# Expert rows back to tokens: one full 32-bit product replaced by two passes over a rounded part and its remainder

## The chip, the core and the metric

The kernel runs on one core of a Trainium2 chip. The metric is the device time of one execution in microseconds (us); lower is better. Times are the median of three runs. The trace of one profiled execution shows what each engine did: TensorE (PE; its weight loads are PEld), VectorE (DVE), ScalarE (ACT), GpSimd (POOL), and SyncE (SP), whose queue issues nearly all DMA transfers.

## What is computed

One layer of a hybrid diffusion backbone over 384 tokens (128 of a prompt, 256 of a sample) with 1024 features: modulated norm, one input projection, two chunked scans (SSD and gated delta), an output projection with a gated residual, then a mixture of 32 experts with top-2 choice inside the best of four groups, and a last norm. The change touches the experts alone:

```
for grp in range(N_EXPERT_GROUPS):
    a = jnp.einsum('td,edf->tef', t, lp['w_gate'][sl])
    u = jnp.einsum('td,edf->tef', t, lp['w_up'][sl])
    act = jax.nn.silu(a) * u * comb[:, sl, None]
    out = out + jnp.einsum('tef,efd->td', act, lp['w_down'][sl])
x = x + gt2 * out
```

## The kernel before

The first 690 us hold everything ahead of the experts. Then 16 pairs of experts follow (`NPAIR` = 16, numbered 0 to 15). A pair has 128 slots, 64 for each of its two experts; each slot holds one token that chose that expert. Weights of a pair are 12 MB: two gate matrices (`ring_a`), two up matrices (`ring_b`) and two down matrices (`mix` and `kv`, each in two halves), 2 MB a matrix. There is one buffer for each, so a matrix of pair i + 1 is loaded when pair i has been multiplied by the one before it. SP issues these loads in the fixed order gate, up, first halves of down, second halves of down, all in one DMA queue. Ahead of each it waits for the products (`gate_mm`, `up_mm`, `down_mm`) that free the buffer.

PE runs the steps of a pair in the order in which the code is written. For pair i, inside the loop (lines 1138 to 1146):

1. `hidden_products(i, 0)`, the gate product, once both gate matrices have landed (line 1082 waits, line 1085 multiplies);
2. `hidden_products(i, 1)`, the up product, likewise from `ring_b`;
3. `spread(i - 1)` (lines 1109 to 1116): the output rows of the pair before go back to their tokens. `e_y` has 128 slots x 1024 features, `sel_t` is a matrix of zeros and ones, slots x 384 tokens. There are six products, m = 0 to 5, for two halves n of the features and three token tiles t, each 128 x 128 by 128 x 512, into the PSUM banks 7, 5, 6 in turn. Product m waits until VectorE has added the result that lay in its bank (`acc_added`), and m = 0 and m = 2 also wait for the two halves of `e_y` (`y_half`);
4. `turn_hidden(i)` and `turn_rows(i + 1)`, transposes of the activated hidden rows and of the next pair's gathered rows (lines 1092 and 1077);
5. `down_products(i)`, after ScalarE has copied the turned rows out (`at_ready`) and VectorE has done all six additions (`acc_added`).

The last pair stands outside the loop in another order: gate(15), spread(14), up(15), turn, down(15), spread(15).

VectorE does for a pair, in this order: the activation product (line 1927), `add_spread` of the pair before (line 1934, six additions into `y_acc`, shown in the trace as `x_ssd`), a copy of turned rows (line 1919), `slot_rows` (line 1937 makes `sel_t`, lines 1938 and 1940 the modulation row), and `evict` (line 1946, two halves: the down result in PSUM times the modulation row gives `e_y`). ScalarE does the SiLU of the gate (1455), the copy of turned hidden rows (1459) and one of turned input rows (1451). After the pairs, for each token tile, ScalarE squares and sums (1488), makes a reciprocal root, and VectorE scales (1985); a tile can start when the additions m = t and m = 3 + t of pair 15 are done.

In the trace `temp` holds `e_y`, `sel_t`, the turned rows and more.

Of the kernel before, what the change touches and what calls it, by code (L numbers as in the profile page):

```python
# [5 lines left out]
P = 128  # L6
# [53 lines left out]
def hybrid_step(nc, x_t, xs_t, pos_t, params, masks, w_ada, w_in, w_out, h0_ssd, s0_dn, router, final_rows, w_gate, w_up, w_down,  # L60
# [5 lines left out]
    with ctx:  # L66
# [49 lines left out]
            pass  # L116
        with nc.sbuf_tensor("sel_b", [P, 8, TT, 2 * CAP], fp32r) as sel_b:
            pass
        temp = sb("temp", [P, 8704])

        def carve(start, *dims):
# [87 lines left out]
        conv_out = sem("conv_out")  # L209
        tok_mm = sem("tok_mm")  # L210
        z_ready = sem("z_ready")
        na_ready = sem("na_ready")
        ln_ready = sem("ln_ready")
        log_ready = sem("log_ready")
        cum_mm = sem("cum_mm")
        cum_ready = sem("cum_ready")
        exps_ready = sem("exps_ready")
        qk_sq = sem("qk_sq")
        qk_sum = sem("qk_sum")
        qk_rs = sem("qk_rs")  # L220
# [194 lines left out]
        at_ready = sem("at_ready")  # L415
        down_mm = sem("down_mm")
        y_half = sem("y_half")
        spread_mm = sem("spread_mm")
        acc_added = sem("acc_added")
        gt2_ready = sem("gt2_ready")  # L420
# [194 lines left out]
        def _(pe):  # L615
# [52 lines left out]
            for n, (load, c, kind, i) in list(enumerate(blocks))[1:]:  # L668
                pe.wait_ge(split_ready, n + 1)
                if 3 <= n < CONV_BLOCKS + 3:  # L670
                    pe.wait_ge(conv_done, n - 2)
                elif n >= 3:
                    pe.wait_ge(block_out, n - 2 - CONV_BLOCKS)
                w_hi, w_lo = w_split[:, n % 4, 0, :, :], w_split[:, n % 4, 1, :, :]
                for k in range(KD):
                    for x, (w, h) in enumerate(((w_hi, h1_hi), (w_lo, h1_hi), (w_hi, h1_lo))):
                        last = nc.tensor.matmul(ps[:, 2 + n % 3, 0:ROW], w[:, k, :], h[:, k, :],  # L677
                                                start=(k == 0 and x == 0), stop=(k == KD - 1 and x == 2))
                last.then_inc(block_mm, 1)
                if n == 9:  # L680
                    pe.wait_ge(masks_in, 32)

                    pe.wait_ge(wab_in, 32)
                    for t in range(TT):
                        for k in range(KD):
                            at = ROW_SEGS[min(t, 1)][0] + max(t - 1, 0) * P
                            last = nc.tensor.matmul(ps[:, 5, 64 * t:64 * t + 64], h1_t[:, k, at:at + P],
                                                    w_ab[:, k, :], start=(k == 0), stop=(k == KD - 1))
                    last.then_inc(tok_mm, 1)
                if kind == "z" and i == 3:  # L690

                    pe.wait_ge(log_ready, 1)
                    half_ones = {"first64": mask("ones64")[:, 0:1].to_broadcast([P, P]), "last64": mask("ones64")[:, P - 1:P].to_broadcast([P, P])}
                    for t in range(TT):
                        for m, a, b, o in (("upper", 0, 16, 0), ("lower", 16, 32, 16), ("upper64", 32, 40, 32), ("lower64", 40, 48, 40),
                                           ("ones", 0, 32, 48), ("ones64", 32, 48, 80), ("first64", 32, 48, 96), ("last64", 32, 48, 112)):
                            last = nc.tensor.matmul(ps[:, 6, t * P + o:t * P + o + b - a], half_ones[m] if m in half_ones else mask(m), g_log[:, t, a:b], start=True, stop=True)
                    last.then_inc(cum_mm, 1)
                if kind == "z" and i:
                    norm_sum(i - 1)  # L700
# [408 lines left out]
            def spread(i):  # L1109
                for m in range(2 * TT):  # L1110
                    n, t = m // TT, m % TT
                    if m in (0, 2):
                        pe.wait_ge(y_half, i * 2 + 1 + m // 2)
                    pe.wait_ge(acc_added, i * 6 + m + 1)
                    nc.tensor.matmul(ps[:, (7, 5, 6)[m % 3], :], sel_t[:, t * P:(t + 1) * P], e_y[:, n * 512:(n + 1) * 512],  # L1115
                                     start=True, stop=True).then_inc(spread_mm, 1)

            turn_x1(0)
            select_rows()
# [62 lines left out]
        def _(act):  # L1182
# [59 lines left out]
            for n, (load, c, kind, i) in enumerate(blocks):  # L1242
# [7 lines left out]
                else:  # L1250
# [3 lines left out]
                    if i == 0:  # L1254
                        conv_silu(CONV_BLOCKS - 1)
                    elif i == 1:

                        act.wait_ge(na_ready, 1)
                        nc.scalar.preload_act_table_set("natural_log_exp_and_others")
                        nc.scalar.activation(sg[:, 2, :, :], sg[:, 1, :, :], ACT.Exp)  # L1260
                        nc.scalar.activation(g_beta, ps[:, 5, 0:192].rearrange("p (t c) -> p t c", t=TT)[:, :, 48:64], ACT.Exp, scale=-1.0)
                        link(nc.scalar.activation(sg[:, 4, 0, :], cols("a_log"), ACT.Exp))
                        nc.scalar.activation(sg[:, 3, :, :], sg[:, 2, :, :], ACT.Ln, bias=1.0).then_inc(ln_ready, 1)
                    else:
                        norm(i - 2)
                        if i == 4:
                            act.wait_ge(cum_ready, 1)
                            nc.scalar.activation(sg[:, 0, :, :], sg[:, 1, :, :], ACT.Exp)
                            nc.scalar.activation(sg[:, 2, :, 0:32], g_dt, ACT.Ln)
                            nc.scalar.activation(g_nec, cums[:, :, 32:48], ACT.Exp)  # L1270
                            nc.scalar.activation(g_tot, cums[:, :, 48:128], ACT.Exp).then_inc(exps_ready, 1)

            norm(2 * KD - 2)
            norm(2 * KD - 1)
# [190 lines left out]
            for i in range(2):  # L1465
                for n in range(2):
                    last = nc.scalar.copy(gt2_row[:, i, n * 512:(n + 1) * 512], ps[:, 4 + 2 * i + n, :])
            last.then_inc(rows_ready, 1)
            turned_hidden(0)
            turned_half(1)  # L1470
            with act.Fori(1, NPAIR - 1) as i:
                silu_of_gate(i)
                turned_hidden(i)
                turned_half(i + 1)
            silu_of_gate(NPAIR - 1)
            turned_hidden(NPAIR - 1)
            with act.If(more_than_cap(act)):
                with act.Fori(0, N_EXPERTS) as e:
                    for t in range(TT):
# [12 lines left out]
        def _(dve):  # L1492
# [68 lines left out]
            dve.wait_ge(tok_mm, 1)  # L1561
            gp = ps[:, 5, 0:192].rearrange("p (t c) -> p t c", t=TT)
            link(V.tensor_tensor(sg[:, 0, :, :], gp[:, :, 0:48], cols("gate_bias").unsqueeze(1).to_broadcast([P, TT, 48]), ALU.add))
            V.scalar_tensor_tensor(sg[:, 1, :, :], sg[:, 0, :, :], -1.0, sg[:, 0, :, :], ALU.mult, ALU.min).then_inc(na_ready, 1)
            dve.wait_ge(ln_ready, 1)
            link(V.scalar_tensor_tensor(sg[:, 5, :, :], sg[:, 0, :, :], 0.0, sg[:, 3, :, :], ALU.max, ALU.add))
            V.tensor_scalar(g_dt, sg[:, 5, :, 0:32], 1e-30, None, ALU.max)
            V.scalar_tensor_tensor(g_log, sg[:, 5, :, :], -1.0, sg[:, 4, 0:1, :].to_broadcast([P, TT, 48]), ALU.mult, ALU.mult).then_inc(log_ready, 1)
            link(V.tensor_scalar(g_beta, g_beta, 1.0, None, ALU.add))
            link(V.reciprocal(g_beta, g_beta))  # L1570
            square(2)
# [2 lines left out]
            scale(1)  # L1574
            dve.wait_ge(cum_mm, 1)
            link(V.tensor_copy(cums[:, :, :], ps[:, 6, 0:TT * P].rearrange("p (t c) -> p t c", t=TT)))
            V.tensor_tensor(sg[:, 1, :, :], cums[:, :, 48:96], cums[:, :, 0:48], ALU.subtract).then_inc(cum_ready, 1)
            square(4)
            scale(2)
            dve.wait_ge(exps_ready, 1)  # L1580
            V.tensor_tensor(g_dte, g_dt, sg[:, 0, :, 0:32], ALU.mult)
            V.tensor_tensor(g_be, g_beta, sg[:, 0, :, 32:48], ALU.mult)
            V.tensor_scalar(g_ngc, cums[:, :, 32:48], -1.0, None, ALU.mult)
# [350 lines left out]
                    V.tensor_tensor(a, a, ps[:, (7, 5, 6)[m % 3], :], ALU.add).then_inc(acc_added, 1)  # L1934

            def slot_rows(i):
                V.tensor_scalar(sel_t, iota_w, slot_info[:, i, 0:1] if isinstance(i, int) else slot_info[:, bass.ds(i, 1), 0], None, ALU.is_equal)
                V.tensor_scalar(gt2_slot, gt2_row[:, 0, :], at_pair(slot_class[:, 0, :], i), None, ALU.mult).then_inc(gt2_ready, 1)
                dve.wait_ge(gt2_ready, 2 * i + 1)
                V.scalar_tensor_tensor(gt2_slot, gt2_row[:, 1, :], at_pair(slot_class[:, 1, :], i), gt2_slot, ALU.mult, ALU.add).then_inc(gt2_ready, 1)  # L1940
# [1 line left out]
            def evict(i):  # L1942
                dve.wait_ge(gt2_ready, 2 * i + 2)
                for n in range(2):
                    dve.wait_ge(down_mm, 3 * i + n + 2)
                    V.tensor_tensor(e_y[:, n * 512:(n + 1) * 512], ps[:, 5 + n, :], gt2_slot[:, n * 512:(n + 1) * 512], ALU.mult).then_inc(y_half, 1)

            dve.wait_ge(h2t_mm, TT + 1)
            V.tensor_copy(xg[:, 0:512], ps[:, 0, :]).then_inc(rows_selected, 1)
# [17 lines left out]
            evict(0)  # L1967
            slot_group(2)
            turned_half(1)
            dve.wait_ge(x1t_ready, TT)  # L1970
            with dve.Fori(1, NPAIR - 1) as i:
                activations(i)
# [1 line left out]
                turned_half(i + 1)  # L1974
                slot_rows(i)
                evict(i)
            add_spread(NPAIR - 2)
            activations(NPAIR - 1)
            slot_rows(NPAIR - 1)
            evict(NPAIR - 1)  # L1980
            add_spread(NPAIR - 1)

            def finish(t):
# [112 lines left out]
```

## Time and profile before

| what | value |
|---|---|
| median of three runs | 1211.86 us (1210.86 to 1212.13) |
| profiled execution, its own time | 1209.77 us |
| span of its trace | 1207.9 us |
| PE, PEld, DVE, ACT, POOL busy | 92%, 61%, 44%, 25%, 19% |
| HBM read / written | 278.09 MB / 4.72 MB |

The profiled execution took 2.1 us less than the median of the runs, and 1.9 us of its time lie outside the span. Times below are counted from the start of the span. A matmul's recorded duration reaches over its start by the time that its last columns need to come out, so neighbours overlap in the rows; how fast matmuls follow each other is read from the chain of waits, where each piece begins where the one before it ended. A full 32-bit matmul is recorded as two entries, one matmul with `float32r` operands as one; twelve entries of line 1115 are thus six products.

### The profile page before, as it was taken

The numbers are of one execution on the slowest core, as the hardware profiler recorded it, in microseconds if no ns is written. First come the engines' busy times: TensorE is split into PE (matmuls) and PEld (weight loads), VectorE is DVE, ScalarE is ACT, GpSimd is POOL, SyncE is SP. The second block draws the span as 40 slices with busy tenths as digits, with TensorE's granted clock in tenths as the row PEclk, the third lists the DMA queues.
The fourth block names the chain that finished last, engine by engine and source line by source line (L and its number), as shares of the span: only waits on it lengthen the run. The fifth ranks groups of instructions, "written<-read, shape, count | busy, mean of one in ns | idle before, by whom it ended". The sixth has DMA issues, their size and how long they took to land.

```text
span 1207.9 us, 21446 instructions
## 1 busy us (share of the span) xinstructions
PE 1107.8 (92%) x8988; PEld 732.2 (61%) x8988; DVE 526.6 (44%) x938; ACT 304.4 (25%) x724; POOL 224.5 (19%) x180
## 2 busy tenths in 40 slices
PE   3799999998798899999899899999998999999996
PEld 1599999997564689999655454444343434333442
DVE  1676776333765466666520243333333333333344
ACT  2432334455543224555200241000000000000002
POOL 0554555341132222222000100000000000000000
PEclk9899999899797999999999988999999999999999
DMA  9642343215024420010403269999999999999992
GB/s 359 234 140 71 139 140 127 83 71 227 18 109 177 176 73 4 4 38 4 158 1 139 107 248 403 374 425 426 425 425 425 426 425 425 426 426 424 424 424 95
DMA packets 52316, 279.06 MB, mean 231 GB/s; under 512 B 6424, under 2 KB 13848, under 8 KB 32784
## 3 DMA queue, kind: packets, MB, share of 16 engines
q1 hardware_dynamic: 48704, 270.09, 55.4%
q0 software_dynamic: 3536, 7.85, 1.8%
q8 instruction: 60, 0.98, 0.3%
q14 instruction: 16, 0.13, 0.0%
HBM read 278.09 MB, written 4.72 MB: 234 GB/s over the span
## 4 chain that ended last, share of the span: by engine, by line
PE 65%; DMA 22%; DVE 6%; ACT 3%; issue 2%; SPq 1%; POOL 1%; DVEq 0%; ACTq 0%
DMA ring_b<-in_w_up 20%; PE ps L677 18%; PE ps L1085 13%; PE ps L918 7%; PE ps L1103 3%; PE ps L844 3%; PE ps L856 2%; PE ps L853 2%; PE ps L1115 2%; DMA ring_b<-in_w_ada 2%; PE ps L625 2%; PE ps L767 1%; PE ps L747 1%; PE ps L903 1%; PE ps L894 1%
## 5 line engine op out<-in xcount | busy, mean ns | idle before, releaser
L677 PE MATMUL ps<-h_hi,w_split 128*128 128x392 f32 x784 | 209.1, 348 | 0.6 <-POOL w_split L534 0.6
L677 PEld LDWEIGHTS ps<-h_hi,w_split 128*128 128x128 f32 x784 | 144.6, 189 | 5.0 <-POOL w_split L534 1.0
L1085 PE MATMUL ps<-ring_b,temp 128*64 128x512 f32 x512 | 119.9, 622 | 20.1 <-DMA ring_b<-in_w_up 20.1
L677 PE MATMUL ps<-h_lo,w_split 128*128 128x392 f32 x392 | 134.0, 342 | 0.0
L534 POOL TENSOR_TENSOR w_split<-ring_a,w_split 128x1024 fp32r<-128x1024 f32 x46 | 110.8, 2409 | 106.5 <-ACT w_split L1215 106.5
L1085 PE MATMUL ps<-ring_a,temp 128*64 128x512 f32 x512 | 115.5, 603 | 1.0 <-DVE temp L1919 1.0
L1103 PE MATMUL ps<-mix,temp 128*64 128x512 f32 x256 | 112.9, 594 | 2.4 <-issue 0.7
L1103 PE MATMUL ps<-kv,temp 128*64 128x512 f32 x256 | 113.3, 595 | 0.0
L1927 DVE SCALAR_TENSOR_TENSOR temp<-temp,silu_c,ps 128x512 f32<-128x512 f32 x16 | 12.0, 747 | 225.1 <-PE ps L1085 223.2
L1085 PEld LDWEIGHTS ps<-ring_b,temp 128*64 128x64 f32 x512 | 43.2, 143 | 95.4 <-issue 95.4
L1540 DVE SCALAR_TENSOR_TENSOR temp<-ps,pc,temp 128x388 f32<-128x388 f32 x136 | 84.6, 622 | 4.8
L1115 PE MATMUL ps<-temp 128*128 128x512 f32 x192 | 86.7, 601 | 0.0
L1085 PEld LDWEIGHTS ps<-ring_a,temp 128*64 128x64 f32 x512 | 43.9, 139 | 68.6 <-issue 68.5
L1215 ACT CAST w_split<-ring_a 128x1024 fp32r<-128x1024 f32 x46 | 48.3, 1049 | 133.1 <-PE ps L677 133.1
L1934 DVE TENSOR_TENSOR x_ssd<-x_ssd,ps 128x512 f32<-128x512 f32 x96 | 66.1, 689 | 23.9 <-PE ps L1115 23.9
L677 PEld LDWEIGHTS ps<-h_lo,w_split 128*128 128x128 f32 x392 | 74.0, 189 | 0.0
L1103 PEld LDWEIGHTS ps<-mix,temp 128*64 128x64 f32 x256 | 33.8, 137 | 62.9 <-issue 62.1
L568 POOL TENSOR_TENSOR temp<-bc,masks_sb 128x256 f32<-128x256 f32 x60 | 45.7, 776 | 118.8 <-DVE bc L1688 71.7
L1115 PEld LDWEIGHTS ps<-temp 128*128 128x128 f32 x192 | 35.2, 190 | 51.2 <-issue 50.4
L1459 ACT COPY temp<-ps 128x512 f32<-128x512 f32 x16 | 9.4, 586 | 218.3 <-PE ps L1092 218.3
L591 POOL DMA_INDIRECT temp<-h_rows,cur_tok x15 | 16.9, 1128 | 248.3 <-PE ps L1077 247.3
L1703 DVE TENSOR_TENSOR temp<-temp,ps 128x512 f32<-128x512 f32 (+1 forms) x60 | 38.1, 635 | 53.8 <-PE ps L856 53.5
(308 smaller groups left out, 1570.0 us busy)
## 6 DMA issues: line engine op xcount, KB each, us to landing
ring_a<-in_w_gate SPq DMA_DIRECT2D x32, 2048.0 KB, 16.9
ring_b<-in_w_up SPq DMA_DIRECT2D x32, 2048.0 KB, 18.1
mix<-in_w_down SPq DMA_DIRECT2D x32, 1024.0 KB, 14.9
kv<-in_w_down SPq DMA_DIRECT2D x32, 1024.0 KB, 17.0
ring_a<-in_w_in SPq DMA_DIRECT2D x11, 2048.0 KB, 7.7
ring_a<-in_w_ada SPq DMA_DIRECT2D x6, 2048.0 KB, 10.0
ring_b<-in_w_ada SPq DMA_DIRECT2D x6, 2048.0 KB, 18.9
ring_a<-in_w_out SPq DMA_DIRECT2D x2, 2048.0 KB, 14.4
```

The source lines that it names most:

```text
L534: nc.gpsimd.tensor_tensor(w_split[:, n % 4, 1, :, :], slots[slot_of[load]][:, :, c:c + P], w_split[:, n % 4, 0, :, :].bitcast(fp32), ALU.s ...
L568: nc.gpsimd.tensor_tensor(dn_off[a][lev % 2], dn_m[a], mask(f"lev{par}_{LEVELS[lev]}").unsqueeze(1).to_broadcast([P, 4, DN_CHUNK]), ALU.mu ...
L677: last = nc.tensor.matmul(ps[:, 2 + n % 3, 0:ROW], w[:, k, :], h[:, k, :], start=(k == 0 and x == 0), stop=(k == KD - 1 and x == 2))
L844: last = nc.tensor.matmul(A[rows, h, :], off[rows, h, :], mask("eye")[rows, :] if lev == 0 else d[rows, h, :], start=True, stop=True, tile ...
L918: last = nc.tensor.matmul(ps[:, 4 + b % 4, 0:TOK], slots[slot_of[load]][:, k % KD, (b % 4) * P:(b % 4 + 1) * P], mix[:, k, :], start=(k == ...
L1085: last = nc.tensor.matmul(ps[64 * e:64 * e + 64, 2 + n, :], xg_t[:, k, 64 * e:64 * e + 64], slots[2 * n + e][:, k, :], start=(k == 0), sto ...
L1103: last = nc.tensor.matmul(ps[64 * e:64 * e + 64, 5 + n, :], e_act_t[:, f, 64 * e:64 * e + 64], down[4 + e][:, f, n * 512:(n + 1) * 512], s ...
L1115: nc.tensor.matmul(ps[:, (7, 5, 6)[m % 3], :], sel_t[:, t * P:(t + 1) * P], e_y[:, n * 512:(n + 1) * 512], start=True, stop=True).then_inc ...
L1215: nc.scalar.copy(w_split[:, n % 4, 0, :, :], slots[slot_of[load]][:, :, c:c + P]).then_inc(hi_ready, 1)
L1540: ins = V.scalar_tensor_tensor(c_acc, row[:, j:j + W5], col("conv_w", CONV_W * i + j), c_acc, ALU.mult, ALU.add)
L1703: V.tensor_tensor(dn_dd[a][g][:, at:512], dn_dd[a][g][:, at:512], ps[:, a, at:512], ALU.subtract).then_inc(d_ready[a], 1)
L1934: V.tensor_tensor(a, a, ps[:, (7, 5, 6)[m % 3], :], ALU.add).then_inc(acc_added, 1)
```

## The change

The token selector is now written as `float32r` (`sel_r`), and each half of `e_y` is split in two `float32r` parts: ScalarE writes the rounded part `e_y_hi` (`rounded`), then VectorE writes the remainder `e_y_lo` = `e_y` - `e_y_hi` (`remains`) in the place of `e_y`. Each of the six products of `spread` becomes two `float32r` products that add up in one PSUM bank. No new buffer memory is used: `e_y_hi` lies in a part of `temp` that is free by then, `sel_r` in that of `sel_t`. Five semaphores of the gate computation ahead of the experts are merged into two, with the same waits.

```diff
             def spread(i):
                     if m in (0, 2):
-                        pe.wait_ge(y_half, i * 2 + 1 + m // 2)
+                        pe.wait_ge(y_lo, i * 2 + 1 + m // 2)
                     pe.wait_ge(acc_added, i * 6 + m + 1)
-                    nc.tensor.matmul(ps[:, (7, 5, 6)[m % 3], :], sel_t[:, t * P:(t + 1) * P], e_y[:, n * 512:(n + 1) * 512],
-                                     start=True, stop=True).then_inc(spread_mm, 1)
+                    nc.tensor.matmul(ps[:, (7, 5, 6)[m % 3], :], sel_r[:, t * P:(t + 1) * P], e_y_hi[:, n * 512:(n + 1) * 512], start=True, stop=False)
+                    nc.tensor.matmul(ps[:, (7, 5, 6)[m % 3], :], sel_r[:, t * P:(t + 1) * P], e_y_lo[:, n * 512:(n + 1) * 512],
+                                     start=False, stop=True).then_inc(spread_mm, 1)
...
+            def rounded(i):
+                for n in range(2):
+                    act.wait_ge(y_half, i * 2 + n + 1)
+                    nc.scalar.copy(e_y_hi[:, n * 512:(n + 1) * 512], e_y[:, n * 512:(n + 1) * 512]).then_inc(y_hi, 1)
...
             turned_half(1)
+            act.wait_ge(info_mm, 3)
+            rounded(0)
             with act.Fori(1, NPAIR - 1) as i:
                 silu_of_gate(i)
                 turned_hidden(i)
                 turned_half(i + 1)
+                rounded(i)
             silu_of_gate(NPAIR - 1)
             turned_hidden(NPAIR - 1)
+            rounded(NPAIR - 1)
...
+            def remains(i):
+                for n in range(2):
+                    dve.wait_ge(y_hi, i * 2 + n + 1)
+                    sl = slice(n * 512, (n + 1) * 512)
+                    V.tensor_tensor(e_y_lo[:, sl], e_y[:, sl], e_y_hi[:, sl].bitcast(fp32), ALU.subtract).then_inc(y_lo, 1)
...
                 evict(i)
+                remains(i)
             add_spread(NPAIR - 2)
             activations(NPAIR - 1)
             slot_rows(NPAIR - 1)
             evict(NPAIR - 1)
+            remains(NPAIR - 1)
             add_spread(NPAIR - 1)
```

PE, inside the loop, from the up product into `spread(i - 1)`, before the change (each matmul row is one program instruction; m = 0, 1 and 2 are shown):

```order
L1085 MATMUL ps<-ring_b,temp 64x512 x15
L1113 ISA
L1114 ISA [waits y_half]
L1115 MATMUL ps<-temp 128x512 [waits acc_added]
L1114 REGISTER_ALU
L1115 MATMUL ps<-temp 128x512 [waits acc_added]
L1113 REGISTER_ALU
L1114 REGISTER_ALU [waits y_half]
L1115 MATMUL ps<-temp 128x512 [waits acc_added]
```

The same place with the change:

```order
L1087 MATMUL ps<-ring_b,temp 64x512 x15
L1115 ISA
L1116 ISA [waits y_lo]
L1117 MATMUL ps<-e_y_hi,sel_r 128x512 [waits acc_added]
L1118 MATMUL ps<-e_y_lo,sel_r 128x512
L1116 REGISTER_ALU
L1117 MATMUL ps<-e_y_hi,sel_r 128x512 [waits acc_added]
L1118 MATMUL ps<-e_y_lo,sel_r 128x512
```

Each product has become a pair, and the wait for the finished half of `e_y` has become one for its remainder; the waits for the additions stand where they stood.

VectorE at the end, from the last pair's eviction on, before the change:

```order
L1940 SCALAR_TENSOR_TENSOR masks_sb<-q_t,silu_c,masks_sb 128x1024 [waits gt2_ready]
L1946 TENSOR_TENSOR temp<-ps,masks_sb 128x512 [waits down_mm,gt2_ready]
L1946 TENSOR_TENSOR temp<-ps,masks_sb 128x512 [waits down_mm]
L1934 TENSOR_TENSOR x_ssd<-x_ssd,ps 128x512 [waits spread_mm] x6
L454 TENSOR_LOAD most [waits most_ready]
```

The same place with the change:

```order
L1952 SCALAR_TENSOR_TENSOR masks_sb<-q_t,silu_c,masks_sb 128x1024 [waits gt2_ready]
L1958 TENSOR_TENSOR temp<-ps,masks_sb 128x512 [waits down_mm,gt2_ready]
L1958 TENSOR_TENSOR temp<-ps,masks_sb 128x512 [waits down_mm]
L1964 TENSOR_TENSOR e_y_lo<-temp,e_y_hi 128x512 [waits y_hi] x2
L1946 TENSOR_TENSOR x_ssd<-x_ssd,ps 128x512 [waits spread_mm] x6
```

Two subtractions, each after a copy on ScalarE, now stand between the last eviction and the first of the last six additions.

## Rows read from the trace of the kernel before

**Rows 1.** The page, bandwidth in 40 slices of 30.2 us each.
```profile
GB/s 359 234 140 71 139 140 127 83 71 227 18 109 177 176 73 4 4 38 4 158 1 139 107 248 403 374 425 426 425 425 425 426 425 425 426 426 424 424 424 95
```

**Rows 2.** Stretches of 2 us: engines' busy time; clock, DMA share, GB/s come last.
```profile
756.00:758.00 2.00, 2.00 (x13) 0.65 (x10) 0.00 (x0) 0.60 (x1) 0.00 (x0) 1.00 0.00 0
...
1184.00:1186.00 2.00, 1.15 (x6) 0.34 (x3) 1.14 (x3) 0.00 (x0) 0.00 (x0) 1.00 0.02 8
```

**Rows 3.** Stretches of 10 us: PE busy, granted clock, DMA share, GB/s.
```profile
760.00:770.00 10.00, 10.00 (x40) 1.00 1.01 434
...
1160.00:1170.00 10.00, 10.00 (x49) 1.00 0.99 419
```

**Rows 4.** The chain that ended last, pieces in order of time: start, duration, what.
```profile
1151.71 5.35 PE ps L1115 x12
...
1158.49 7.09 PE ps L1103 x32
1165.58 6.87 PE ps L1085 x32
1172.45 5.35 PE ps L1115 x12
1177.80 7.04 PE ps L1085 x32
...
1187.13 7.09 PE ps L1103 x32
1194.22 3.65 PE ps L1115 x8
...
1198.61 1.16 ACT temp L1488 x2
```

**Rows 5.** Line 493's issues around 1144.5, second gate matrix of pair 15, its landing.
```profile
L493 SPq DMA_DIRECT2D ring_a<-in_w_gate x1: 333/333/333, 1144.5 to 1144.5; - x1
...
DMA to landing us min/median/max: 19.8/19.8/19.8
```

**Rows 6.** The same around 1152.2, second up matrix of pair 15.
```profile
L493 SPq DMA_DIRECT2D ring_b<-in_w_up x1: 381/381/381, 1152.2 to 1152.2; - x1
...
DMA to landing us min/median/max: 21.8/21.8/21.8
```

**Rows 7.** Timeline of PE, up products of four pairs, with the idle time before them.
```profile
932.34 8.78 PE L1085 MATMUL ps<-ring_b,temp 128*64 128x512 f32 x32 [2.98 <-DMA ring_b<-in_w_up]
...
1084.19 7.09 PE L1085 MATMUL ps<-ring_b,temp 128*64 128x512 f32 x32 [2.39 <-DMA ring_b<-in_w_up]
...
1114.39 8.60 PE L1085 MATMUL ps<-ring_b,temp 128*64 128x512 f32 x32 [2.37 <-DMA ring_b<-in_w_up]
...
1144.62 7.09 PE L1085 MATMUL ps<-ring_b,temp 128*64 128x512 f32 x32 [0.90 <-DMA ring_b<-in_w_up]
```

**Rows 8.** A short stretch inside the third of these: PE busy, clock, DMA share, GB/s.
```profile
1115.59:1116.79 1.20, 1.20 (x4) 0.50 1.03 430
```

**Rows 9.** The chain in the projection, 24 float32r products of 392 columns.
```profile
274.43 4.28 PE ps L677 x24
```

**Rows 10.** Timeline of VectorE, at the start of spread(13) and at the last eviction.
```profile
1151.86 0.75 DVE L1927 SCALAR_TENSOR_TENSOR temp<-temp,silu_c,ps 128x512 f32<-128x512 f32 x1 [14.27 <-PE ps L1085]
...
1152.80 0.69 DVE L1934 TENSOR_TENSOR x_ssd<-x_ssd,ps 128x512 f32<-128x512 f32 x1 [0.20 <-PE ps L1115]
...
1194.26 0.69 DVE L1946 TENSOR_TENSOR temp<-ps,masks_sb 128x512 f32<-128x512 f32 x1 [0.95 <-PE ps L1103]
```

**Rows 11.** Line 1934, the additions: shortest, median and longest in ns.
```profile
L1934 DVE TENSOR_TENSOR x_ssd<-x_ssd,ps x96: 687/689/690, 764.8 to 1199.6; 128x512 f32<-128x512 f32 x96
```

**Rows 12.** Line 1530, a VectorE subtraction that writes float32r.
```profile
L1530 DVE TENSOR_TENSOR h_lo<-kv,h_hi x8: 566/566/568, 41.9 to 45.3; 128x392 fp32r<-128x392 f32 x8
```

**Rows 13.** The page, ScalarE casts to float32r: busy us, mean ns, idle before.
```profile
L1215 ACT CAST w_split<-ring_a 128x1024 fp32r<-128x1024 f32 x46 | 48.3, 1049 | 133.1 <-PE ps L677 133.1
L1459 ACT COPY temp<-ps 128x512 f32<-128x512 f32 x16 | 9.4, 586 | 218.3 <-PE ps L1092 218.3
```

More of the change, by code:

```diff
@@ L118, in hybrid_step @@
             pass
+        with nc.sbuf_tensor("e_y_hi", [P, D_MODEL], fp32r) as e_y_hi, nc.sbuf_tensor("below_e_y_lo", [P, 6656 - D_MODEL], fp32), \
+                nc.sbuf_tensor("e_y_lo", [P, D_MODEL], fp32r) as e_y_lo, nc.sbuf_tensor("sel_r", [P, TOK], fp32r) as sel_r:
+            pass
         temp = sb("temp", [P, 8704])
@@ L211, in hybrid_step @@
         z_ready = sem("z_ready")
-        na_ready = sem("na_ready")
-        ln_ready = sem("ln_ready")
-        log_ready = sem("log_ready")
+        gate_sums = sem("gate_sums")
+        gate_funcs = sem("gate_funcs")
         cum_mm = sem("cum_mm")
-        cum_ready = sem("cum_ready")
-        exps_ready = sem("exps_ready")
         qk_sq = sem("qk_sq")
@@ L417, in hybrid_step @@
         y_half = sem("y_half")
+        y_hi = sem("y_hi")
+        y_lo = sem("y_lo")
         spread_mm = sem("spread_mm")
@@ L690, in _ @@
                 if kind == "z" and i == 3:
-                    pe.wait_ge(log_ready, 1)
+                    pe.wait_ge(gate_sums, 2)
                     half_ones = {"first64": mask("ones64")[:, 0:1].to_broadcast([P, P]), "last64": mask("ones64")[:, P - 1:P].to_broadcast([P, P])}
@@ L1256, in _ @@
                     elif i == 1:
-                        act.wait_ge(na_ready, 1)
+                        act.wait_ge(gate_sums, 1)
                         nc.scalar.preload_act_table_set("natural_log_exp_and_others")
@@ L1262, in _ @@
                         link(nc.scalar.activation(sg[:, 4, 0, :], cols("a_log"), ACT.Exp))
-                        nc.scalar.activation(sg[:, 3, :, :], sg[:, 2, :, :], ACT.Ln, bias=1.0).then_inc(ln_ready, 1)
+                        nc.scalar.activation(sg[:, 3, :, :], sg[:, 2, :, :], ACT.Ln, bias=1.0).then_inc(gate_funcs, 1)
                     else:
@@ L1266, in _ @@
                         if i == 4:
-                            act.wait_ge(cum_ready, 1)
+                            act.wait_ge(gate_sums, 3)
                             nc.scalar.activation(sg[:, 0, :, :], sg[:, 1, :, :], ACT.Exp)
@@ L1270, in _ @@
                             nc.scalar.activation(g_nec, cums[:, :, 32:48], ACT.Exp)
-                            nc.scalar.activation(g_tot, cums[:, :, 48:128], ACT.Exp).then_inc(exps_ready, 1)
+                            nc.scalar.activation(g_tot, cums[:, :, 48:128], ACT.Exp).then_inc(gate_funcs, 1)
             norm(2 * KD - 2)
@@ L1563, in _ @@
             link(V.tensor_tensor(sg[:, 0, :, :], gp[:, :, 0:48], cols("gate_bias").unsqueeze(1).to_broadcast([P, TT, 48]), ALU.add))
-            V.scalar_tensor_tensor(sg[:, 1, :, :], sg[:, 0, :, :], -1.0, sg[:, 0, :, :], ALU.mult, ALU.min).then_inc(na_ready, 1)
-            dve.wait_ge(ln_ready, 1)
+            V.scalar_tensor_tensor(sg[:, 1, :, :], sg[:, 0, :, :], -1.0, sg[:, 0, :, :], ALU.mult, ALU.min).then_inc(gate_sums, 1)
+            dve.wait_ge(gate_funcs, 1)
             link(V.scalar_tensor_tensor(sg[:, 5, :, :], sg[:, 0, :, :], 0.0, sg[:, 3, :, :], ALU.max, ALU.add))
             V.tensor_scalar(g_dt, sg[:, 5, :, 0:32], 1e-30, None, ALU.max)
-            V.scalar_tensor_tensor(g_log, sg[:, 5, :, :], -1.0, sg[:, 4, 0:1, :].to_broadcast([P, TT, 48]), ALU.mult, ALU.mult).then_inc(log_ready, 1)
+            V.scalar_tensor_tensor(g_log, sg[:, 5, :, :], -1.0, sg[:, 4, 0:1, :].to_broadcast([P, TT, 48]), ALU.mult, ALU.mult).then_inc(gate_sums, 1)
             link(V.tensor_scalar(g_beta, g_beta, 1.0, None, ALU.add))
@@ L1576, in _ @@
             link(V.tensor_copy(cums[:, :, :], ps[:, 6, 0:TT * P].rearrange("p (t c) -> p t c", t=TT)))
-            V.tensor_tensor(sg[:, 1, :, :], cums[:, :, 48:96], cums[:, :, 0:48], ALU.subtract).then_inc(cum_ready, 1)
+            V.tensor_tensor(sg[:, 1, :, :], cums[:, :, 48:96], cums[:, :, 0:48], ALU.subtract).then_inc(gate_sums, 1)
             square(4)
             scale(2)
-            dve.wait_ge(exps_ready, 1)
+            dve.wait_ge(gate_funcs, 2)
             V.tensor_tensor(g_dte, g_dt, sg[:, 0, :, 0:32], ALU.mult)
@@ L1936, in slot_rows @@
             def slot_rows(i):
-                V.tensor_scalar(sel_t, iota_w, slot_info[:, i, 0:1] if isinstance(i, int) else slot_info[:, bass.ds(i, 1), 0], None, ALU.is_equal)
+                V.tensor_scalar(sel_r[:, :], iota_w, slot_info[:, i, 0:1] if isinstance(i, int) else slot_info[:, bass.ds(i, 1), 0], None, ALU.is_equal)
                 V.tensor_scalar(gt2_slot, gt2_row[:, 0, :], at_pair(slot_class[:, 0, :], i), None, ALU.mult).then_inc(gt2_ready, 1)
@@ L1969, in _ @@
             turned_half(1)
+            remains(0)
             dve.wait_ge(x1t_ready, TT)
```

## The prediction

> **What bounds the kernel now.** I read four views in this order. The page's bandwidth row first: from slice 26 of 40 on (755 us) the core moves 425 GB/s in every slice until the last [rows 1]. The pairs of experts, some 450 us of the span, therefore look bound by their weights. The narrow stretches say where that begins. At 756 to 758 nothing moves, since PE is still in the gate product of pair 1 that frees the first buffer [rows 2]; between 760 and 1170, 41 stretches of 10 us from 434 GB/s to 419, the DMA engines are busy for 98% or more of each [rows 3]. The first spread of the kernel runs at 763.7, after that last gap. A shorter spread lets SP issue loads earlier, but into a queue that already holds work; it can't make the queue faster. Then the waits of PE: in each pair the waiting ends with the landing of the up matrix, and the last time that this happens is at 1144.62, for pair 14 [rows 7]. From there to the end the chain is PE, then VectorE and ScalarE, with no DMA. That tail of 63 us is the only place where PE time is span time. It holds three spreads: spread(13) at 1151.71, spread(14) at 1172.45 and spread(15) at 1194.22 [rows 4]. So of 16 spreads 13 save nothing.
>
> The landings in the tail come next, since they limit how far it can be pulled in. The second gate matrix of pair 15 lands at 1144.5 + 19.8 = 1164.3 [rows 5], the second up matrix at 1152.2 + 21.8 = 1174.0 [rows 6]; both keep their place in the queue. The stream has ended by 1184 [rows 2].
>
> **A spread that is free of waits.** Now six products take 5.35 us [rows 4], 0.89 each, and VectorE's 0.69 for an addition [rows 11] hides in that. For the `float32r` product the nearest row is the projection: 24 products of 392 columns in 4.28 us [rows 9], 0.178 each, which by columns is 0.23 for 512. A pair is then 0.46. If they ran no faster than an entry of today's they would take 0.43 each, 0.86 a pair, and nothing would be gained; I take 0.46, as the operand type is the same, and keep 0.86 for the range. PE now outruns VectorE. Before, the first addition starts 1.09 us after its spread [rows 4, 10], of which 0.86 is the product and 0.23 the way to VectorE. Afterwards it starts at 0.69, and additions follow every 0.69. Products 3, 4 and 5 wait for additions 0, 1 and 2, so the last starts at 0.69 + 3 x 0.69 + 0.05 = 2.81 and PE is free at 3.27: 2.1 us less. In spread(13) VectorE first does the activation product, from 0.15 to 0.90 after the start [rows 4, 10], so the first addition starts at 0.92, PE is free at 3.5, and the sixth addition ends at 5.06. `down_products` waits for that; its start was 6.78 after the spread's [rows 4] and becomes 5.1: 1.7 us less, limited by VectorE.
>
> **Splitting `e_y`.** Inside the loop a pair's two ScalarE casts and two subtractions follow its evictions. Their next user is a spread that comes after a gate and an up product, 14 us later; on ScalarE only a SiLU 7 us later is behind them, on VectorE only the next pair's activation. The cover is ample: zero. For pair 0 they come after the copies that the first gate product waits for: zero. In the last pair nothing covers them. Count from the start of the second eviction, 1194.26 [rows 10]. Before, the fourth addition ended and ScalarE's square began at 1198.61 [rows 4], 4.35 later. Afterwards: eviction to 0.69; meanwhile the cast of the first half is done; the first subtraction takes 0.69 to 1.33 (0.57 for 392 columns [rows 12] makes about 0.65 for 512), the second cast 0.72 to 1.33 (half of 1.05 for 1024, and 0.59 for a copy of 512 [rows 13]), the second subtraction 1.38 to 2.0. Spread's first product starts at 1.38, its result can be added from 2.07, and four additions end at 4.83. The square begins 0.5 later than now. With casts and subtractions of 0.8 each it would be 0.8.
>
> **The tail, step by step.** PE starts up(14) at 1144.62, by DMA, as before. Whether that product then takes 7.1 or 8.7 us is the open point. PE waits for each up matrix; after 2.98 and 2.37 us of waiting the product took 8.78 and 8.60, after 2.39 it took 7.09 [rows 7]; in the long ones the granted clock was 0.50 for a stretch [rows 8], that is 1.2 GHz. A slow product eats 1.5 to 1.7 us, so the next wait is short: 0.90 ahead of up(14), behind the slow up(13) [rows 7]. The change takes 1.7 to 2 us of PE's work out of each pair, so waits become 2.5 to 4.5 us instead of 0.7 to 3. I expect most up products, up(14) among them, to start slow: +1.6.
> Case A, slow up(14): it ends at 1153.3, spread(13) starts 1.6 late and gives back 1.7, down(14) ends at 1165.5 as now, gate(15) has landed and runs as now, spread(14) saves 2.1, up(15) starts at 1175.7 (landed 1174.0). Then +0.5 at the end. Sum: +1.6 - 1.7 - 2.1 + 0.5 = **-1.7 us**.
> Case B, up(14) at full clock: down(14) would end at 1163.9, gate(15) waits for 1164.3 plus 0.1, so only 1.2 of 1.7 is kept; spread(14) -2.1 brings up(15) to 1174.5, still after its landing. Sum: -1.2 - 2.1 + 0.5 = **-2.8 us**.
>
> The Trainium skill speaks against the change here. "TensorE: Matmul & The Clock Gate", section "HAM oscillation — how this bites in real kernels", says that a loop in which TensorE waits for DMA between groups of products falls back to the halved clock at each wait. Rows 7 and 8 agree in part: some waits did this and some didn't. By the rule up(14) starts slow and B falls away, and the spread after the last pair's wait may be slow as well, which is case C.
>
> **The rivals.** C: besides up(14), spread(15) runs at the halved clock, since PE now idles 1.4 us ahead of it, after two idle times under 0.9 each. A pair of products is then 0.92, the fourth addition ends 5.96 after 1194.26 and the square starts 1.6 late instead of 0.5: -0.6 us. Against it: the shortest wait in rows 7 that cost clock is 2.37.
> D: the `float32r` products of 512 columns are no faster (0.86 a pair). Then nothing is saved and the exposed casts and subtractions cost 1.5: +1.5 us. Against it stand rows 9.
> E, slower: the clock doesn't recover between waits. PE's work in a pair falls from 27.8 us (1144.62 to 1177.80, less one spread [rows 4, 7]) to 26 of 30.2 (1114.39 to 1144.62 [rows 7]), and if half speed returns for two or three further stretches like that of rows 7 (1.6 each) in gate(15), up(15) and down(15), then A and C become -0.6 + 1.6 x 2 or 3, +2.6 to +4.2: 1214.5 to 1216. It decides from the second such stretch on. For it: the engine is less busy. Against it: from 1144 on no wait for DMA is left in the tail, and the clock was 1.00 in the stretch of 1160 to 1170 [rows 3].
> F: the queue isn't as full as it looks and earlier issues gain bandwidth, 0.5% of 420 us: 2 us more, -3.7. Against it: rows 3.
> The merged semaphores keep every wait where it was: zero.
>
> **The numbers.** A 0.45, B 0.22, C 0.10, D 0.06, E 0.09, F 0.08. The sums are against the profiled execution (1209.77, span 1207.9); I carry them as differences to the median of 1211.86: A 1210.2, B 1209.1, C 1211.3, D 1213.4, E 1215, F 1208.2. The forecast is A, 1210.2. The range leaves out E and part of F: 1208.3 to 1213.0. What a measurement of this kernel can tell is about 0.2%, 2.4 us, so faster means below 1209.4: B, F and a small part of A, 0.33. Slower means above 1214.3: E, 0.08. The rest is 0.59.
>
> **What would show it.** Right: 192 entries for spread at 0.21 to 0.24 us each in place of 192 at 0.43; additions every 0.69 with no idle time; waits for the up matrix grown by 1.7 to 2 us a pair; bandwidth between 760 and 1170 unchanged; from up(15)'s start 2.1 less. The open point is read from the length of up(14), the cost at the end from the time between the last eviction and the first square (4.35 before, 4.85 forecast). Wrong: any gap of the DMA stream after 760 before or after, a spread whose PE time is above 4 us, a clock below 1.00 after 1160, or landings of pair 15 that moved.

## The result, and the profile after

| | before | changed |
|---|---|---|
| median of 22 executions each | 1210.6 us | 1207.1 us (1204.85 to 1212.47) |
| profiled execution, its own time | 1209.77 us | 1207.35 us |
| span | 1207.9 us | 1205.6 us |

The ratio is 0.9969 with a 95% interval of 0.9957 to 0.9981: the changed kernel is 3.75 us faster, between 2.3 and 5.2. (The two medians differ by 3.5. One of the 22 executions of the kernel before took 2818 us; without it its median is 1210.4.) The forecast was 1.7 us faster, with a range of 1208.3 to 1213.0 us, which the measured 1207.1 lies below. The kernel before was itself measured 1.3 us lower over 22 executions than over the first three; by the ratio alone the first median would have become 1208.1, still just outside.

The bandwidth row of the changed kernel's page reads as [rows 1] did:

```profile
GB/s 358 236 141 70 140 141 115 83 82 227 18 86 199 176 73 4 4 38 4 158 1 140 82 258 403 364 425 426 425 425 426 426 425 425 425 425 426 425 426 130
```

From slice 26 on the stream of weights is as dense as it was. The groups of the new instructions, from the same page (busy us, mean ns, idle time before):

```profile
L1946 DVE TENSOR_TENSOR x_ssd<-x_ssd,ps 128x512 f32<-128x512 f32 x96 | 58.7, 681 | 6.3 <-PE ps L1118 6.3
...
L1475 ACT CAST e_y_hi<-temp 128x512 fp32r<-128x512 f32 x32 | 19.7, 618 | 100.9 <-DVE temp L1958 100.9
```

The 96 additions used to sit idle for 23.9 us in all behind the products of line 1115; now it is 6.3. The timeline of PE shows the up products of pairs 13 and 14 and the gate product of pair 14 between them:

```profile
1114.88 7.09 PE L1087 MATMUL ps<-ring_b,temp 128*64 128x512 f32 x32 [2.80 <-DMA ring_b<-in_w_up]
1135.20 7.09 PE L1087 MATMUL ps<-ring_a,temp 128*64 128x512 f32 x32 [1.24 <-DMA ring_a<-in_w_gate]
1145.06 7.09 PE L1087 MATMUL ps<-ring_b,temp 128*64 128x512 f32 x32 [2.77 <-DMA ring_b<-in_w_up]
```

PE now waits for the gate matrices as well (1.24), which it never did before, and a little longer for the up matrices. (up(14) means the up product of pair 14, gate(0) the gate product of pair 0, and so on.) The chain that ended last, from there on, answers to [rows 4]:

```profile
1143.02 21.58 DMA ring_a<-in_w_gate
...
1164.73 7.09 PE ps L1087 x32
1171.82 0.43 PE ps L1117
1172.25 0.23 PE ps L1118
...
1173.40 0.36 PE ps L1117
...
1175.19 7.04 PE ps L1087 x32
...
1184.52 7.10 PE ps L1105 x32
...
1191.65 0.69 DVE temp L1958
1192.34 0.61 DVE e_y_lo L1964
...
1192.99 0.50 PE ps L1117
1193.50 0.25 PE ps L1118
1193.77 2.49 DVE x_ssd L1946 x4
...
1196.29 1.16 ACT temp L1500 x2
```

From up(14)'s start to the first square it was 53.99 us (1144.62 to 1198.61) and is 51.23 (1145.06 to 1196.29). A `float32r` product takes 0.23 and spread(14) 3.37 from start to up(15), against 5.35. The end of the chain shows the new cost: eviction, subtraction, and only then the first product of the last spread. From down(15)'s start to the first square it was 11.48 (1187.13 to 1198.61) and is 11.77 (1184.52 to 1196.29).

### The profile page after: what moved, and what is told of

It is laid out like the page before. It is cut to its first block, busy times and chain, and to the rows that moved or that the text cites. A ratio compares the mean times of both kernels' runs of the same rounds, so it can differ in the third digit from the quotient of the medians.

```text
span 1205.6 us, 21539 instructions
## 1 busy us (share of the span) xinstructions
PE 1084.9 (90%) x8988; PEld 729.3 (60%) x8988; DVE 538.7 (45%) x970; ACT 324.2 (27%) x756; POOL 224.6 (19%) x180
## 4 chain that ended last, share of the span: by engine, by line
PE 64%; DMA 23%; DVE 6%; ACT 3%; issue 2%; SPq 1%; POOL 1%; DVEq 0%; ACTq 0%
PE ps L679 18%; DMA ring_b<-in_w_up 16%; PE ps L1087 13%; PE ps L920 7%; DMA ring_a<-in_w_gate 5%; PE ps L846 3%; PE ps L1105 2%; PE ps L855 2%; PE ps L858 2%; DMA ring_b<-in_w_ada 2%; PE ps L627 2%; PE ps L749 1%; PE ps L769 1%; PE ps L905 1%; PE ps L896 1%
## 5 line engine op out<-in xcount | busy, mean ns | idle before, releaser
L1087 PE MATMUL ps<-ring_b,temp 128*64 128x512 f32 x512 | 124.9, 644 | 33.3 <-DMA ring_b<-in_w_up 33.3
L1946 DVE TENSOR_TENSOR x_ssd<-x_ssd,ps 128x512 f32<-128x512 f32 x96 | 58.7, 681 | 6.3 <-PE ps L1118 6.3
L1958 DVE TENSOR_TENSOR temp<-ps,masks_sb 128x512 f32<-128x512 f32 x32 | 22.1, 692 | 60.0 <-PE ps L1105 60.0
L1475 ACT CAST e_y_hi<-temp 128x512 fp32r<-128x512 f32 x32 | 19.7, 618 | 100.9 <-DVE temp L1958 100.9
```

Source lines behind the costliest of these rows:

```text
L1087: last = nc.tensor.matmul(ps[64 * e:64 * e + 64, 2 + n, :], xg_t[:, k, 64 * e:64 * e + 64], slots[2 * n + e][:, k, :], start=(k == 0), sto ...
```

## Three intervals from the first pair to the end

All traces below are read with the same three intervals, because the totals scatter more than the effect (both kernels: 8 us from lowest to highest) and much of the scatter sits in two of them: from gate(0)'s start to gate(1)'s (**entrance**), from gate(1) to up(14) (**stream**), and from up(14) to the first square (**tail**). All are differences of two starts in the timeline of PE or in the chain. Ahead of them lies everything up to gate(0), which starts at 712.6 to 714.3 in these nine traces; behind them the last 9.3 us are the same in both kernels.

| trace | entrance | stream | up(14) lasts | tail |
|---|---|---|---|---|
| before, first | 33.4 | 397.2 | 7.1 | 53.99 |
| before, r5 | 36.8 | 397.1 | 8.8 | 55.71 |
| before, r11 | 34.7 | 396.6 | 7.1 | 53.99 |
| before, r13 | 33.4 | 397.3 | 8.7 | 55.64 |
| before, r15 | 36.7 | 397.6 | 8.7 | 55.56 |
| changed, first | 34.7 | 396.4 | 7.1 | 51.23 |
| changed, r1 | 36.7 | 397.3 | 8.8 | 52.11 |
| changed, r14 | 36.9 | 397.4 | 8.5 | 51.80 |
| changed, r16 | 37.0 | 397.0 | 7.1 | 51.24 |

The stream takes 397 us in either kernel. The tail has two values in each kernel, set by whether up(14) starts at 1.2 or at 2.4 GHz: the granted clock was 0.50 from 1145.12 to 1147.00 in r13, and 1.00 from 1146 to 1152 in the first trace of the change. The text calls an up product slow when it starts at 1.2 GHz. The entrance has its own scatter of 3.6 us, also with PE's clock: down(0) took 7.09 at a granted clock of 1.00 in the first trace of before and 8.78 at 0.80 in r1, and the 33 small products behind it 3.78 and 4.92.

The means of the nine traces add up as follows, change less before: up to gate(0) -0.2, entrance +1.3 (35.0 before, 36.3 changed), stream -0.1, tail -3.4 (54.98 and 51.60), together -2.4. The times of the same nine executions also differ by 2.4 on average. So the tail is where the change gains; the longer entrance takes a third of it back in these traces, and whether that belongs to the change or to the draw of nine executions is not shown.

## The experiments

**r1, the change again.**

> The changed kernel once more, for its own trace beside the next three. Theory T (tail): the gain is that of the spreads behind the last wait for DMA. From the start of up(14) to the first square it takes 51.2 us where up(14) runs at full clock, and about 1.1 more where it starts slow. Theory Q (queue): shorter spreads in the loop let the DMA queue end sooner. Both expect 3 to 4 us below the kernel before, as measured over many runs; by T the landing of pair 15's second up matrix counted from that of pair 14's stays at 29.4 us.

Ratio to before 0.998 (0.9963 to 0.9996), 2.4 us, where 3 to 4 were expected. Tail 52.11 with a slow up(14), 0.9 more than in the first trace, for an expected 1.1. The second up matrix of pair 15 lands at 1156.4 + 20.1 = 1176.5, 29.4 us after that of pair 14 (1147.07): the queue's pace is unchanged.

```profile
1147.20 8.77 PE L1087 MATMUL ps<-ring_b,temp 128*64 128x512 f32 x32 [2.81 <-DMA ring_b<-in_w_up]
```

**r2, only the last pair with the full product.**

```diff
-                        pe.wait_ge(y_lo, i * 2 + 1 + m // 2)
+                        pe.wait_ge(y_half if isinstance(i, int) and i == NPAIR - 1 else y_lo, i * 2 + 1 + m // 2)
...
+                    if isinstance(i, int) and i == NPAIR - 1:
+                        nc.tensor.matmul(ps[:, (7, 5, 6)[m % 3], :], sel_r[:, t * P:(t + 1) * P].bitcast(fp32), e_y[:, n * 512:(n + 1) * 512],
+                                         start=True, stop=True).then_inc(spread_mm, 1)
+                        continue
...
-            rounded(NPAIR - 1)
...
-            remains(NPAIR - 1)
```

> Only the last pair keeps the full 32-bit product, without cast and subtraction; all others are split. T: the end is no longer exposed to the split, so the first square comes 0.3 us sooner after down(15), and the kernel is 0.3 us faster than the change (3 to 4 us below before). Q expects no difference from the change but the same 0.3.

Ratio 0.9975 (0.9959 to 0.999). The tail is 51.77 (1147.99 to 1199.76) with up(14) at 8.72, 0.34 less than in r1 with the same slow start. The part that the edit touches shows it without the clock: from down(15)'s start to the first square it takes 11.48 (1188.28 to 1199.76), as in the kernel before, against 11.76 in r1 (1187.55 to 1199.31). So the exposed casts and subtractions cost 0.3, and keeping the last pair as it was gives it back. In the averages 0.3 can't be seen.

**r3, the loop's spreads full again.**

```diff
+                    if not isinstance(i, int):
+                        nc.tensor.matmul(ps[:, (7, 5, 6)[m % 3], :], sel_r[:, t * P:(t + 1) * P].bitcast(fp32), e_y[:, n * 512:(n + 1) * 512],
+                                         start=True, stop=True).then_inc(spread_mm, 1)
+                        continue
```

The remainder goes to free memory of its own here, so that `e_y` stays whole.

> The spreads of pairs 0 to 13 (inside the loop) are full 32-bit products again, those of pairs 14 and 15 are split; casts and subtractions are made for every pair. T: only spread(13) of the three in the tail loses its saving, spread(14) keeps 2.6 less a wait, the end costs 0.3: 1.8 us below before, that is 1 to 2 us above the change. Q: the fourteen spreads of the loop were most of it, so it is within 1 us of before, or above.

```profile
1201.88 1.16 ACT temp L1504 x2
```

up(14) starts at 1148.07, slow, and the tail is 53.81: 1.9 below the 55.71 of before in that state and 1.7 above the change's 52.11. That is spread(13) given back, and spread(14) kept. The ratio, 0.9967 (0.9949 to 0.9986), doesn't separate it from the change, so the expected 1 to 2 us above the change are seen in the trace alone (medians 1208.87 here, 1209.15 in r1). The ratio speaks against theory Q in so far as the fourteen loop spreads can't be most of the gain.

**r4, almost no spread in the loop.**

```diff
-nc.tensor.matmul(ps[:, (7, 5, 6)[m % 3], :], ..., e_y_hi[:, n * 512:(n + 1) * 512], start=True, stop=False)
+w = 512 if isinstance(i, int) else 8
+nc.tensor.matmul(ps[:, (7, 5, 6)[m % 3], 0:w], ..., e_y_hi[:, n * 512:n * 512 + w], start=True, stop=False)
```

and likewise for the remainder's product and for the addition. The kernel thus leaves out 504 of 512 columns in 14 pairs, and its output is wrong; it serves for the time alone.

> Leaves work out: in the loop, spread multiplies and adds 8 of 512 columns, in the same order and with the same waits; pairs 14 and 15 as in the change. PE's work in each of 14 pairs falls by a further 3 us. T: the landings of pair 15 limit the tail, so the time is that of the change within 0.5 us. Q: as much again as the change gained, 3 us or more below the change.

```profile
1142.91 8.69 PE L1087 MATMUL ps<-ring_b,temp 128*64 128x512 f32 x32 [2.75 <-DMA ring_b<-in_w_up]
```

```profile
1194.18 1.16 ACT temp L1501 x2
```

The stream takes 397.5 us (745.45 to 1142.91), although PE has some 3 us less to do in each of 14 pairs, and the tail is 51.27, as in the best case of the change. The ratio is 0.9986 (0.9971 to 1.0), no lower than the change's. Earlier issues gain no bandwidth; theory Q falls. And the landing of pair 15's second gate matrix, not PE, is the floor of the tail: gate(15) waits 0.52 for it although up(14) was slow, and starts 19.72 after up(14) (19.67 in the first trace of the change). With spread(13) all but gone the tail is no shorter than 51.2.

**r5, the kernel before again.**

> The kernel before once more, for a second trace. From gate(1)'s start to up(14)'s start 397.3 us, as in every trace so far. If up(14) starts at full clock, the first square comes 54.0 us after it; if it starts slow (1.2 GHz), 55.6 us. Theory K (clock): both occur in this kernel, and the first trace had the favourable one. The rival, that the tail of the kernel before is always 54.0, expects 54.0 again.

```profile
1138.76 7.07 PE L1085 MATMUL ps<-ring_a,temp 128*64 128x512 f32 x32
1148.20 8.78 PE L1085 MATMUL ps<-ring_b,temp 128*64 128x512 f32 x32 [2.37 <-DMA ring_b<-in_w_up]
1170.68 7.07 PE L1085 MATMUL ps<-ring_a,temp 128*64 128x512 f32 x32
```

```profile
1203.91 1.16 ACT temp L1488 x2
```

The tail is 55.71, stream 397.1, as expected. This trace shows the step that failed: the kernel before has the slow up(14) too, and pays it in full, 1.7 us, since nothing in its tail waits for a landing.

**r6, filler products in the loop of the changed kernel.**

```diff
                 hidden_products(i, 0)
+                for _ in range(3):
+                    nc.tensor.matmul(ps[:, 7, :], mask("ident"), xg_t[:, 0:4, :], start=True, stop=True)
                 hidden_products(i, 1)
```

> The changed kernel with three more products of 512 columns (2.6 us, result thrown away) between the gate and the up product in each pass of the loop, where PE waits 2.7 us for the up matrix. K: no up product of the loop starts slow any more, up(14) takes 7.1 us, the tail from up(14) to the first square is 51.2 us in the trace, and on average the kernel gains what slow starts of up(14) cost, 0 to 1 us. If PE's work were the bound, it would be up to 2.6 us slower per pair, 36 us in all.

Every up product read from the trace takes 7.09 us, and the tail is 51.29 (1145.68 to 1196.97). The filler occupies the wait:

```profile
1142.87 2.84 PE L1145 MATMUL ps<-temp,masks_sb 128*128 128x512 f32 x6
1145.68 4.91 PE L1087 MATMUL ps<-ring_b,temp 128*64 128x512 f32 x21
```

Thus idle time is what costs the clock. With 2.8 us more PE work in each pair the stream is 398.4 (747.25 to 1145.68), 1 us longer and not 36: PE isn't the bound. (With the same filler it is 397.3 in r8 and 397.6 in r9.) The average, 0.9982 (0.9968 to 0.9995), is no better than the change's, so the gain of up to 1 us isn't shown.

**r7, the same filler at the entrance.**

```diff
             pe.wait_ge(rows_ready, 1)
+            for _ in range(3):
+                nc.tensor.matmul(ps[:, 7, :], mask("ident"), xg_t[:, 0:4, :], start=True, stop=True)
             turn_hidden(0)
```

> The changed kernel with three such products once, ahead of the first turn of hidden rows (turn_hidden(0)), where PE waits 3 us for VectorE. In the traces so far down(0) and the small products behind it take 12 to 15.5 us by the clock, and gate(1) starts 33.4 to 36.9 us after gate(0); the whole kernel is shifted by that. K: with the filler down(0) takes 7.1 us and gate(1) starts 33.4 us after gate(0), 1 to 2 us faster on average than the change and less scattered. The rival, that the scatter has another source: the interval still varies, no gain.

This failed. The chain:

```profile
723.16 7.02 PE ps L1087 x32
730.18 2.77 PE ps L1135 x6
732.95 0.48 PE ps L1094 x4
...
734.09 7.09 PE ps L1105 x32
741.18 5.03 PE ps L1048 x33
746.21 1.85 PE ps L1079 x8
```

down(0) does run at full clock (7.09), but the up product ends at 730.18 and the turn would have started 1.8 us before it now does (18.6 us after gate(0) in the first trace, 20.4 here): the idle time was about 1 us of PE, not 3, and the filler overran it. Then the 33 small products of line 1048 took 5.03, at a granted clock of 0.74 from 741 to 746; they took 3.78 in the first trace of the change and 4.92 in r1, which has no filler. So the slow stretch was not removed but moved. Entrance 36.6, close to the 36.7 to 37.0 of three of the four traces of the change, and tail 52.00. The ratio is 0.9994 (0.998 to 1.0008), so on average the gain of the change isn't seen here; the one trace doesn't show where it went.

**r8, both fillers and the last pair full.**

> Both fillers, and the full 32-bit product for the last pair alone: meant to be the best of all. K and T: entrance 33.4, up(14) to the first square 50.9 (51.2 less 0.3), so 1 to 3 us below the change and 5 to 6 below before.

Tail 51.00 (1148.29 to 1199.29), as expected; entrance 35.6 with the same fault as r7, where 33.4 was expected; ratio 0.9998 (0.9983 to 1.0013), where 5 to 6 us below before were expected. What was meant to be the best kernel is no faster than before on average, and the entrance explains only 2.2 us of that. gate(0), ahead of both fillers, starts at 715.42 in this trace, the latest of all; with one trace it can't be said whether that is chance.

**r9, the loop's filler and the last pair full.**

> The changed kernel with the filler products in the loop only and the full 32-bit product for the last pair, the entrance as it was. Theory K and T: from up(14)'s start, at full clock, to the first square 51.0 us; on average 0.3 us below r6 and 0.3 to 1.3 below the change, about 4 below before. The interval from gate(0) to gate(1) keeps its scatter of 33.4 to 36.9.

Tail 51.01 (1145.67 to 1196.68), the shortest with r8's. Ratio 0.9973 (0.996 to 0.9987), median 1207.91 against 1210.49. It beats before, but isn't told apart from the change (0.9969 and 0.998) or from r2.

**r10, two filler products in the loop of the kernel before.**

> The kernel before with two products of 512 columns (1.7 us, result thrown away) between gate and up in each pass of the loop, where PE waits 2.4 us. K: up(14) always at full clock, 54.0 us from there to the first square, and on average faster than before by what slow starts of up(14) cost it, up to 1.7 us, 0.8 if they come half of the time. Rival (slow starts are no part of the difference between the kernels): no gain.

The tail is 53.99 (1145.87 to 1199.86) with up(14) at 7.09, as expected. The average is not: 1.0007 (0.9995 to 1.002), 0.6 us below before at best. By the five traces of before, with a mean tail of 54.98, it should have been 1.0 below. So either slow starts of up(14) are rarer in the kernel before than three in five, or something else in this kernel takes the microsecond back; its entrance was 36.7, and the filler lies behind that. Which of the two holds is open. r12, with no work changed, came out as far above before.

**r11, the kernel before, a third trace.**

> The kernel before, a third trace. K: 54.0 us from up(14) to the first square if up(14) takes 7.1 us, 55.7 if it takes 8.6 to 8.8. 397 us from gate(1) to up(14).

Tail 53.99, up(14) 7.09; stream 396.6.

**r12, the merged semaphores alone,** put into the kernel before.

```diff
-        na_ready = sem("na_ready")
-        ln_ready = sem("ln_ready")
-        log_ready = sem("log_ready")
+        gate_sums = sem("gate_sums")
+        gate_funcs = sem("gate_funcs")
...
-        cum_ready = sem("cum_ready")
-        exps_ready = sem("exps_ready")
```

> The kernel before with the merged semaphores of the gate computation alone. Every theory of mine: no difference, 0 within 1.5 us; the same 397 us and the same tail. A rival (the saving sits in the merged waits): the start of gate(0) is earlier and the ratio is that of the change.

Ratio 1.0008 (0.9994 to 1.0022). gate(0) starts at 712.79, inside the range of the other traces. Tail 55.65 (1143.65 to 1199.30) with up(14) at 8.75, stream 397.5: the kernel before with a slow up(14). The merge gains 0.7 us at the most, and no interval shows a gain.

**r13 to r16, two further traces of each kernel.**

> A look at the kernel before. From up(14)'s start to the first square 54.0 us if up(14) takes 7.1, 55.7 if it takes 8.5 to 8.8; gate(0) to gate(1) between 33.3 and 36.9; gate(1) to up(14) 397 us.

> A look at the changed kernel. 51.2 us from up(14) to the first square if up(14) takes 7.1, 52.1 if it takes 8.5 to 8.8; the other two intervals as in the kernel before.

> As for r13, the kernel before. If both states are about as frequent in this kernel as in the changed one, the slow state turns up in about half of the looks at each.

> As for r14, the changed kernel: 51.2 us with a fast up(14), 52.1 with a slow one, each about as often as the other over all the looks.

Both traces of before have a slow up(14) (tails 55.64 and 55.56), those of the change one of each (51.80 and 51.24). In r16 the slow product was that of pair 13, and the next one was fast:

```profile
1117.77 10.09 PE L1087 MATMUL ps<-ring_b,temp 128*64 128x512 f32 x32 [2.78 <-DMA ring_b<-in_w_up]
...
1148.00 7.09 PE L1087 MATMUL ps<-ring_b,temp 128*64 128x512 f32 x32 [1.27 <-DMA ring_b<-in_w_up]
```

Over all traces up(14) is slow in 3 of 5 of the kernel before and in 2 of 4 of the change. The mean tails are 3.4 us apart, and all intervals together 2.4; both lie inside the measured 2.3 to 5.2 and inside r1's 0.5 to 4.5.

## Why the prediction was wrong, point by point

**The bound** was right. The stream is 397 us in the nine traces, 397.5 with PE's work in a pair cut by 5 us (r4) and 398.4 with it raised by 2.8 (r6). Thirteen spreads save nothing; three count. (The 41 stretches of 10 us that the prediction reads as 434 to 419 GB/s lie between 414 and 435; the DMA engines' 98% holds.)

**A spread free of waits** was right to 0.1: 3.37 us for a forecast of 3.27, and down(14) starts 4.9 after spread(13) (1155.97 to 1160.89 in r1) for a forecast of 5.1. Additions follow each other every 0.60, not 0.69: six are recorded as 3.67 us in one piece, each 0.68 long and beginning before the last has ended.

**The exposed split** was over-priced: 0.3 for a forecast of 0.5. From the last eviction to the square it is now 4.64 (1191.65 to 1196.29) for 4.35, where 4.85 was forecast. Cast (0.62) and subtraction (0.61) are what I took; the difference of 0.2 fits the closer additions, three intervals of 0.60 in place of 0.69.

**Cases A and B** each came out as priced. B, full clock: -2.8 forecast, 53.99 to 51.23 = -2.76 measured. A, slow: a tail of 52.3 forecast, 52.1 in r1 and 51.8 in r14.

**The step that failed** is the one that made A the forecast: "Case A, slow up(14)" was subtracted from the one trace in which up(14) ran at full clock, with its +1.6 booked as a cost of the change. I argued that longer waits make slow starts likelier. They do occur more often along the loop (7 to 9 of the 12 up products that waited in each trace of the change, 4 of 11 in each of before), but at pair 14, the one that counts, both kernels meet both states. Like against like the change gives 2.8 (both fast) or 3.5 to 3.9 (both slow: 55.71, 55.64, 55.56 against 52.11 and 51.80), since a slow up(14) costs the old kernel 1.6 to 1.7 and the new one only 0.6 to 0.9: there the wait of 0.6 for gate(15)'s landing takes up a part. Only a slow change against a fast before gives 2. The trace of before was 2.1 us under its own median, and I had written that down without asking in which place: its tail was 1.0 under the mean of five traces, and its entrance 1.6. That the sum of case B, -2.8, lies inside the measured interval is no proof of its own, since the averages of r10 and the entrance leave 1 us open either way.

**The waits** grew otherwise than forecast: not 2 us more ahead of the up matrices (2.4 became 2.8 in most pairs) but, where the up product before ran at full clock, a second wait of 1.25 ahead of the gate matrices: in pairs 4, 5, 13 and 14 of the first trace. Behind a slow up product it is gone, as the slow product fills it. I had computed this landing limit for pair 15 only.

"HAM oscillation" in "TensorE: Matmul & The Clock Gate" (the Trainium skill) says of a kernel with DMA waits of about 3 to 5 us that TensorE falls back to the halved clock at each of them. Taken over to this loop, as the prediction did, that makes up(14) slow in every execution, case A; after waits of 2.7 to 2.8 us the traces show 2 of 3, and one fast start after 1.27. What it says of the cause is borne out by r6, where filled waits left no slow product.

Of the rivals, C didn't occur (in all four traces of the change the last spread's first products take 0.50 and 0.25, in the first after 1.37 us of idle time), D is refuted by 0.23 us a product, E by tails that end at 52.1 at most, F by r4.

**What stays open.** The share of executions with a slow up(14) is known from nine traces only. Removing slow starts (r6, r9, r10) lowered no average, and r10's lies above what the tails say. The entrance was 33.4 to 36.8 in five traces of before and 34.7 to 37.0 in four of the change; whether the change has a part in that wasn't tried. Its chain there is the same up to gate(1). Counting the other runs whose entrance is that of before (r10, r12) or of the change (r2, r3, r4, r6, r9), it was 33.3 to 33.4 in 3 of 7 traces and in 1 of 9 (r4).

## What to carry to other kernels

Where a stream of weights sets the pace, only the work behind its last wait counts; find that point, list the landings behind it, and price the change there, with the landing as a floor. When the profile shows a step with two durations, find out which of them the trace of before has before subtracting: a cost that either kernel may meet belongs on both sides. One execution that lies 2 us under the median had luck somewhere, and the intervals of the chain say where.

## What the runs showed of the hardware that I hadn't expected

The granted clock at a wait is not decided by the wait's length: up products began slow after 2.35 us (r3, r13) and ran at full clock after 3.03 (the first trace of the change). Keeping PE busy through the wait left no slow up product in the loop (r6, r8, r9, r10). Back-to-back VectorE additions from PSUM, 0.68 us each, follow each other every 0.60 us once nothing makes them wait (six in 3.67).
